# FFN of a two-batch transformer layer: output weights in eleven pieces instead of twelve, and a shared pool of seven PSUM banks for the FFN and output products

**Profile.** How to read it: one execution, slowest core, us unless ns; L and a number is a source line. 1 busy time by engine, 2 the same in 40 slices (tenths; PEclk the granted TensorE clock), 3 DMA queues, 4 the chain that set the end, 5 groups by cost and what they waited for, 6 DMA issues and landing times.

```text
span 2992.1 us, 45915 instructions; the slowest of 8 cores (2976.7 to 2992.1 us)
## 1 busy us (share of the span) xinstructions
PE 2899.9 (97%) x15938; PEld 1405.0 (47%) x15938; DVE 998.6 (33%) x1658; ACT 1284.3 (43%) x2194; POOL 210.0 (7%) x303
## 2 busy tenths in 40 slices
PE   6999999999999999899999999999999999999999
PEld 3455555444444444344445555554444444444444
DVE  3334344223344422123213343442333444221111
ACT  5577776233561432134116777761426514310110
POOL 1211000001000000000000000000010000000000
PEclk9999999999999999999999999999999999999999
DMA  8899402547223535566561312114552226444223
GB/s 175 88 120 128 53 12 33 63 67 84 36 36 43 197 113 138 166 172 139 136 109 22 46 26 33 25 25 65 79 70 29 50 34 218 119 125 159 100 81 102
DMA packets 273102, 262.87 MB, mean 88 GB/s; under 512 B 78410, under 2 KB 226032, under 8 KB 272880
## 3 DMA queue, kind: packets, MB, share of 16 engines
q0 software_dynamic: 169648, 153.65, 31.8%
q1 hardware_dynamic: 102304, 105.93, 13.4%
q10 hardware_dynamic: 928, 0.35, 0.1%
HBM read 293.99 MB, written 50.86 MB: 115 GB/s over the span
## 4 chain that ended last, share of the span: by engine, by line
PE 92%; DMA 2%; issue 2%; ACT 2%; DVE 1%; DVEq 0%; POOL 0%; ACTq 0%; POOLq 0%; SPq 0%
PE bank L981 74%; PE bank_tr L981 5%; PE bank L1058 4%; PE bank L1041 4%; PE bank L894 3%; DMA W<-w_br_conv 1%; DMA W<-w_in 1%; DMA W<-w_fo 1%; PE bank_tr L894 1%; ACT tmp L1177 0%; ACT pb L1187 0%; PE bank L1045 0%; PE bank_tr L1008 0%; DVE tmp L1352 0%; DVE R L1337 0%
## 5 line engine op out<-in xcount | busy, mean ns | idle before, releaser
L981 PE MATMUL bank<-R,W 128*128 128x512 bf16 x4416 | 1040.3, 379 | 10.8 <-DVE R L1337 4.5
L981 PEld LDWEIGHTS bank<-R,W 128*128 128x128 bf16 x4416 | 424.7, 98 | 496.7 <-issue 19.6
L1187 ACT ACTIVATE pb<-bank,bias_all,key_scale 128x512 bf16<-128x512 f32 (+3 forms) x640 | 445.1, 712 | 200.3 <-PE bank L1041 121.4
L981 PE MATMUL bank<-VYC,W 128*128 128x512 bf16 (+1 forms) x1600 | 363.0, 370 | 1.4 <-DMA W<-w_br_conv 1.2
L981 PE MATMUL bank<-R,VYC 128*128 128x512 bf16 x1472 | 330.0, 380 | 0.0
L1227 ACT ACTIVATE tmp<-bank 128x512 f32<-128x512 f32 x176 | 104.9, 597 | 473.5 <-PE bank L981 473.2
L1193 ACT ACTIVATE tmp<-bank 128x512 f32<-128x512 f32 x192 | 114.5, 597 | 437.3 <-PE bank L981 437.0
L1442 DVE TENSOR_TENSOR VYC<-bank,tmp 128x512 bf16<-128x512 f32 x176 | 121.7, 692 | 476.2 <-PE bank L981 402.4
L1058 PE MATMUL bank<-VYC,pb 128*128 128x129 bf16 x2176 | 227.9, 220 | 25.4 <-DVE tmp L1352 20.7
L1058 PEld LDWEIGHTS bank<-VYC,pb 128*128 128x128 bf16 x2176 | 169.1, 98 | 162.1 <-issue 58.9
L981 PEld LDWEIGHTS bank<-VYC,W 128*128 128x128 bf16 x1600 | 156.2, 98 | 178.9 <-issue 4.1
(11 more groups left out here) (137 smaller groups left out, 2411.6 us busy)
## 6 DMA issues: line engine op xcount, KB each, us to landing
W<-w_in POOLq DMA_DIRECT2D x62, 512.0 KB, 8.1
xt<-x SPq DMA_DIRECT2D x52, 512.0 KB, 6.0
Q<-out SPq DMA_DIRECT2D x64, 256.0 KB, 3.3
out<-Q SPq DMA_DIRECT2D x64, 256.0 KB, 3.1
VYC<-w_fg POOLq DMA_DIRECT2D x24, 512.0 KB, 6.5
W<-w_fu POOLq DMA_DIRECT2D x22, 512.0 KB, 5.1
VYC<-w_fu POOLq DMA_DIRECT2D x22, 512.0 KB, 4.0
W<-w_fo POOLq DMA_DIRECT2D x22, 512.0 KB, 4.6
```

Of the source, the lines that this page charges most:

```text
L981: m = nc.tensor.matmul(out, lhsT=l, rhs=r, start=(i == 0), stop=(i == len(pairs) - 1))
L1187: act(out=pbs[place[step]][:, c0:512], in_=bank[place[("qk", k)]][:, c0:512], func=AF.Exp, scale=key_scales(h, j // 4)[:, j % 4:j % 4 + 1] ...
```

**Timings so far.**

| | before |
|---|---|
| measured executions | 2990.91, 3303.08 and 3278.8 us (median 3278.8) |
| profiled execution, own time | 2993.64 us |
| its span, slowest core (core 5) | 2992.1 us |
| spans of the eight cores | 2976.7 to 2992.1 us |
| TensorE busy | 2899.9 us, 97% of the span |
| VectorE busy | 998.6 us, 33% |
| ScalarE busy | 1284.3 us, 43% |
| chain that ended last, by engine | PE 92%, DMA 2%, issue 2%, ACT 2%, DVE 1% |
| bytes moved by DMA | 262.87 MB, mean 88 GB/s |

**Computes.**

```python
D_MODEL = 1024; BATCH = 16; SEQ = 2048
D_FF = -(-8 * D_MODEL // (3 * 256)) * 256        # 2816 = 22 * 128

    merged = (jax.nn.sigmoid(ga) * (y_conv @ w_br_conv[l])
              + jax.nn.sigmoid(gb) * (y_fox @ w_br_fox[l])
              + jax.nn.sigmoid(gc) * (y_xa @ w_br_xa[l]))
    x = x + merged @ w_o[l]

    h2 = rms_norm(x, norm2_g[l])
    gu = h2 @ w_ffn_in[l]
    x = x + (jax.nn.silu(gu[..., :D_FF]) * gu[..., D_FF:]) @ w_ffn_out[l]
```

**Modification.** The last 256 rows of `w_ffn_out` (blocks 20 and 21 of 22) become one piece with all 1024 columns, which both halves read, so that the `fo` weights of a block are 11 pieces: five for each half and the shared one. The products `wo`, `fg`, `fu` and `fo` no longer have rings of three or four banks: each takes, of banks 0 to 6, the one whose last reader stands earliest in the list of steps. The matmuls, their number and their order stay as they were.

```diff
@@ build_program: the pieces
             for hb in range(2):
-                for kh in range(6):
-                    chunks[("fo", b, hb, half, kh)] = (4 if kh < 5 else 2, wfo[kh * 512:min((kh + 1) * 512, DFF), cols_])
+                for kh in range(5):
+                    chunks[("fo", b, hb, half, kh)] = (4, wfo[kh * 512:(kh + 1) * 512, cols_])
...
         for hb in range(2):
+            chunks[("fo", b, hb, 2, 5)] = (2, wfo[2560:DFF, :])
...
         if what == "fo":
-            return [k[:4] + (kh,) for kh in range(6)]
+            return [k[:4] + (kh,) for kh in range(5)] + [k[:3] + (2, 5)]
...
+    def blocks(c):
+        if c[0] == "fo":
+            return 2 if c[-1] == 5 else 4
+        return 4 if c[0] in ("v", "wo", "mv") else 8
@@ build_program: the banks
+    stands_at = {step: n for n, step in enumerate(steps)}
+
+    def soonest_free(of):
+        return min(of, key=lambda at: stands_at[users[("bank", at)]] if ("bank", at) in users else -1)
...
-               "wo": ("wo", (3, 4, 5, 6)), "fg": ("F", (0, 1, 2)), "fu": ("F", (0, 1, 2))}
+               "wo": ("any", range(7)), "fg": ("any", range(7)), "fu": ("any", range(7)), "fo": ("any", range(7))}
+    IN_TURN = ("G", "mk", "P")
...
-                take(("mm", k), "bank", next_of(*ring), mm_frees[k[0]](k))
+                at_ = next_of(*ring) if ring[0] in IN_TURN else soonest_free(ring[1])
+                take(("mm", k), "bank", at_, mm_frees[k[0]](k))
@@ tensor_program: what a product of fo reads
                 if what == "fo":
                     _, b, hb, half, tl = k
-                    return [(aT_v[:, f, tl * 128:(tl + 1) * 128], ws[f // 4][:, f % 4, :], cs[f // 4])
+                    cols_ = slice(half * 512, (half + 1) * 512)
+                    return [(aT_v[:, f, tl * 128:(tl + 1) * 128],
+                             ws[f // 4][:, f % 4, :] if f < 20 else ws[5][:, f - 20, cols_], cs[f // 4])
                             for f in range(NF)]
```

More of the change, by code:

```diff
@@ L725, in chunk_tile @@
                 flat = VYC[:, 22528 + i * 2048:22528 + (i + 1) * 2048]
-            return flat.rearrange("p (a b) -> p a b", a=4 if c[0] in ("v", "wo", "mv", "fo") else 8)
+            return flat.rearrange("p (a b) -> p a b", a=blocks(c))
         def col(i):
@@ L852, in cast @@
                     kcn, src = chunks[cast_of[key]]
-                    dst = scratch[key][:, 0:kcn * 2048 // (4 if key[0] in ("v", "wo", "mv", "fo") else 8)]
+                    dst = scratch[key][:, 0:kcn * 2048 // blocks(key)]
                     nc.gpsimd.dma_start(out=dst.rearrange("p (a b) -> p a b", a=kcn),
@@ L867, in pool_program @@
                     e.wait_ge(s_cast[0 if first else 1], 16 * len(ffn if first else others))
-                    n = 2048 // (4 if c[0] in ("v", "wo", "mv", "fo") else 8)
+                    n = 2048 // blocks(c)
                     src = scratch[cast_key(c)][:, 0:kcn * n].rearrange("p (a b) -> p a b", a=kcn)
```

**Predicted.** TensorE, busy 97%, was taken as the bound. From 2990.9 us, at most 10.5 us (twelfth piece) plus 4.1 us (silu) gave 2976.3 us; 2978 us was forecast, allowing for another core's late load, range 2964 to 2995 us.

**Outcome.** Change in run time: -0.61%.

| | before | after |
|---|---|---|
| executions that the ratio compares | 2990.91, 2986.2 us | 2973.78, 2968.71, 2968.74, 2970.49 us |
| median | 3134.86 us (all four) | 2969.61 us |
| ratio after to before | | 0.9939, 95% interval 0.9915 to 0.9963 |
| spans of the eight cores, profiled execution | 2976.7 to 2992.1 us | 2962.3 to 2972.2 us |
| mean of the eight spans | 2982.2 us | 2966.0 us |

In two of the four executions before, the cores of one die ran at a visibly lower granted clock, which lifts that median to 3134.86 us; executions of that kind are left out of the ratios and the mean spans. The change made the kernel faster by 0.61%, about 18 us.

A forecast was written before the change was run, and what follows sets the result against it.

The forecast's parts named there:

- only idle time of TensorE could be saved: Whole kernel: TensorE busy 97% with unchanged matmuls, so only its idle time can go, at most 14.6 us on slowest core.
- the wait for the twelfth weight piece: First product of a block's right half waits for its load: 10.5 us slowest core, 1.7 us fastest; eleven pieces remove it.
- this wait was the main gain of the slowest core: Twelfth-piece wait gives 10.5 us of at most 14.6 us on the slowest core, 9.7 us of it in one wait.
- The sum: At most 10.5 + 4.1 = 14.6 us saved on the slowest core, 1.7 + 4.1 = 5.8 us on the fastest.
- the banks matter little: Choice from seven banks should remove only the FFN's late-silu wait, counted as 4.1 us in the sum.
- one wait for a late silu: In the FFN one product waits twice 2.0 us on every core; seven banks should remove it, 4.1 us in the sum.
- the order of `wo` and `fo` products: Products of `wo` and `fo`: claimed to meet no bank wait worth removing.
- The way to the other side: Late bank reader at joins or second batch's start, or moved loads meeting traffic: 2996 us, slower but within 2%.

**Why the prediction was right in its direction and wrong in what carries it.**

**The main cause.** The change is worth 15 to 18 us of 2988 us, and the larger part comes from the seven banks, not from the weight pieces: 7.6 us of waits for a bank with a late reader stood on every core, and nearly all of it went. With only the choice of banks changed the kernel was 0.34% faster (interval 0.22 to 0.45%), the eight cores 10.7 us on average; with only the output weights in eleven pieces (the pieces alone) it was 0.12% faster (interval -0.02 to 0.26%), the cores 3.7 us; with both 14.8 us on the same chip. Of the banks' part most belongs to the gate and up products: with seven banks for those two alone, beside the pieces, the cores gained 11.2 us.

**That only idle time of TensorE could be saved, and little of it: right for the most part.** The matmuls stayed at 15938 and waits made 12.9 of the 16.2 us by which the mean span fell; the other 3.3 us came out of TensorE's busy time, which the prediction held fixed. The time moved by 0.61%, far inside 2%.

**That the wait for the twelfth weight piece would go: right.** It was 1.7 to 12.3 us by the core and is gone on all of them. The largest, core 7 of the kernel before:

```profile
PE bank L981 <- DMA W<-w_fo: 12.3, 3, 11.1
```

**That this wait was the main gain of the slowest core: wrong.** The sum took 10.5 us for it, from one core of one execution. The mean of the eight cores was 5.6 us, and the pieces alone brought 3.7 us. A part came back: at the end of the first block of output products the wait for a bank, held by an addition whose residual came late, grew with the pieces alone from 1.4 to 3.3 us on average over the eight cores (four of which had a mean granted clock of only 0.963 to 0.973), and to 5.5 us on core 4, with low clock behind it. 5.6 us less this 2.0 us is 3.6 us, near the 3.7 us measured, though each wait is from one execution. On core 5 TensorE met the residual because it came there sooner; on core 4 the residual itself came 3.3 us later, and why is not shown.

**That the banks matter little: wrong, and this is the step that failed.** The prediction counted one wait for a late silu, 4.1 us, and said that the order of `wo` and `fo` products met no bank wait worth removing. Three waits of 1.2, 1.2 and 1.1 us stood on every core where one stage hands over to the next, each for a bank of a ring that is small or shared with the stage before: 3.5 us. The first products of `wo` and of `fo` have 2.3 us of it, and the first gate product of a later block has the rest. The four banks of `wo` were also not four others than those of `fo`: bank 3 stood in both rings. With the silu that is 7.6 us of the 10.7. In the profiled execution with the banks alone the wait for weights was 2.4 us smaller as well (3.2 for 5.6 us), which may be chance, and the busy time fell.

The late silu shows how banks become slack. The timeline of core 5 of the kernel before, ScalarE and TensorE (start us, us, engine line, what, idle time before it and its releaser):

```profile
1152.04 1.06 ACT L1112 ACTIVATE u<-xt 128x1024 bf16<-128x1024 f32 x1 [3.12 <-DVE xt L1432]
...
1153.26 1.28 ACT L1116 ACT_TABLE_LOAD   x1
...
1155.07 1.28 ACT L1227 ACT_TABLE_LOAD   x1
1156.37 1.08 ACT L1227 ACTIVATE tmp<-bank 128x512 f32<-128x512 f32 x2
1157.11 2.96 PE L981 MATMUL bank<-R,W 128*128 128x512 bf16 x8 [2.03 <-ACT tmp L1227]
```

and of the kernel after:

```profile
1154.58 1.28 ACT L1246 ACT_TABLE_LOAD   x1
...
1155.88 1.09 ACT L1246 ACTIVATE tmp<-bank 128x512 f32<-128x512 f32 x2
1156.15 4.05 PE L1000 MATMUL bank<-R,VYC 128*128 128x512 bf16 x18
```

A norm stands between two silus on ScalarE and brings two table loads of 1.28 us; from its start at 1152.04 to the next silu at 1156.37 us ScalarE is away for 4.3 us. With three banks TensorE can run only a few products ahead and stands still for 2.03 us. With seven it works on. ScalarE is as late as before, and nobody waits for it. The Trainium skill, page "ScalarE: Activation LUTs", section "What ACT_TABLE_LOAD costs", gives about 1283 ns for the load, with which the trace agrees, and a drain that brings a switch to 2.66 us; here the next activation starts 0.02 us after the load ends, so the measured switch is the 1.28 us.

**What was left out of the sum: the clock.** A wait was priced at its idle time. Behind a pause the granted clock went down to 0.5, its lower level, and TensorE worked at half pace for a while. Behind the pause of 9.7 us it did 13 matmuls in 5 us instead of 25. Even behind the silu's pause of 2.0 us this happened on some cores, as on core 7 of the kernel before:

```profile
1152.00:1156.00 4.00, 1.97 (x8) 0.86 1.01 230
1156.00:1160.00 4.00, 4.00 (x15) 0.71 0.35 116
```

where after the change it reads:

```profile
1152.00:1156.00 4.00, 4.00 (x21) 1.00 1.11 232
1156.00:1160.00 4.00, 4.00 (x20) 1.00 0.79 235
```

Five matmuls were lost in the second stretch, in which TensorE was busy throughout, 1.1 us at 0.216 us each. With the change TensorE's busy time for the same matmuls fell by 3.3 us (2898.1 to 2894.8 us, mean of six cores). The cost was also shown from the other side: with the twelfth piece loaded later in the old kernel, TensorE's waits grew by 17.6 us but the cores took 22.6 us more, and the mean granted clock fell from 0.9971 to 0.9945. What the traces show behind the waits for weights, 13 matmuls where 25 fit, agrees with the Trainium skill, page "TensorE: Matmul & The Clock Gate", section "HAM oscillation — how this bites in real kernels", by which pauses for DMA bring TensorE back to the lower clock and time at it costs half of itself.

Put together, the forecast of 2978 us was a gain of 13 us and the measured one is 18 us for the slowest core, 16.2 us for the mean core: 7.6 us of bank waits, of which 0.9 us stays, where 4.1 us stood in the sum; 5.6 us for the weights (mean core) where 10.5 us stood; and 3.3 us of slow matmuls where nothing stood. Two terms were too small and one too large, so it is luck that the total came nearer than its parts.

**The way to the other side.** The prediction feared that a bank whose reader comes late would be chosen, or that loads moved into other traffic. A reader that comes late is seen once, mildly; whether moved loads had a part in it is not shown. In the profiled execution of the full change one core (core 7) still waits 4.1 us for a bank, because the multiplication that frees it stands behind the scaling of the next batch's norm in VectorE's stream. VectorE stood idle for 15.1 us before that scaling; the chain of waits puts this down to a transposing DMA that ended at 1299.2 us:

```profile
PE bank L1000 <- DVE VYC L1461: 4.1, 1, 4.1
...
1278.03 21.18 DMA R<-xnb
...
1299.37 1.28 DVE L1269 SCALAR_TENSOR_TENSOR xnb<-xt,st,gt 128x1024 bf16<-128x1024 f32 x1 [15.10 <-ACT st L1139]
1300.57 2.48 DVE L1461 TENSOR_TENSOR VYC<-bank,tmp 128x512 bf16<-128x512 f32 x4
```

That core was the slowest of that execution, 2972.2 us. Seven banks lengthen what TensorE can ride out; they do not remove it.

**What stays open.** How much of the late residual with the pieces alone comes from chance in the traffic of that one execution was not separated. By the slowest core the full change gave 0.61% at first and 0.51% when it was run again, 18 and 15 us; the intervals (0.37 to 0.85% and 0.34 to 0.69%) overlap.

**What to carry to other kernels.**

Where TensorE is 97% busy, add up all the short waits at the joins of stages, not only the longest one, and price each pause with the low clock behind it. In this kernel a ring of three PSUM banks was enough for the steady pace and not for the moments in which a reader runs late (a norm and two table loads in ScalarE's stream, a late residual in VectorE's); letting products take whichever of seven banks is read soonest bought that slack, with one new wait of 4.1 us on one core in one execution as the only cost seen. Removing a late weight load did not give back its whole wait, because the wait for another transfer grew, so look at what TensorE would meet next, and take the size of such a wait from all eight cores and not from the slowest one.

**What the runs showed of the hardware that was not expected.**

The lower clock did not need a long pause. After the same wait of 2.0 us for the silu, near 1155 us of the kernel before, the granted clock was 0.71 over the following 4 us on core 7, and stayed at full on core 0. It fell behind this wait on six of the eight cores, all but 0 and 4. Core 0:

```profile
1156.00:1160.00 4.00, 4.00 (x21) 1.00 0.51 178
1160.00:1164.00 4.00, 4.00 (x20) 1.00 0.11 44
```

So the same short pause cost one core more than another. Before the run with the late twelfth piece such a fall was expected only behind pauses of about 5 us or more; that was too narrow.
